# Attention order and filler placement in a hybrid convolution and attention layer

**Profile.** How to read it: one execution, slowest core, us unless ns; L and a number is a source line. 1 busy time by engine, 2 the same in 40 slices (tenths; PEclk the granted TensorE clock), 3 DMA queues, 4 the chain that set the end, 5 groups by cost and what they waited for, 6 DMA issues and landing times.

```text
span 1120.5 us, 15917 instructions
## 1 busy us (share of the span) xinstructions
PE 1090.4 (97%) x5569; PEld 904.4 (81%) x5569; DVE 791.6 (71%) x1243; ACT 475.7 (42%) x830; POOL 153.0 (14%) x256
## 2 busy tenths in 40 slices
PE   9999999998878999999999999999999999999997
PEld 7888877877767788888888888888888888888886
DVE  6878887546566567786878787777777777555584
ACT  6532252365645755663322323222323257444441
POOL 3300000001011112211122112211211120000031
PEclk9999999999999999999999999999999999999999
DMA  7332213550001255342464446444634689777632
GB/s 277 104 125 60 74 59 113 178 180 20 20 1 57 72 193 188 133 130 93 162 215 159 142 129 215 142 128 162 200 118 143 218 312 375 239 230 226 217 115 83
DMA packets 117334, 168.30 MB, mean 150 GB/s; under 512 B 7880, under 2 KB 73432, under 8 KB 117280
## 3 DMA queue, kind: packets, MB, share of 16 engines
q1 hardware_dynamic: 99648, 107.50, 29.9%
q0 software_dynamic: 16464, 55.89, 14.1%
q10 hardware_dynamic: 1168, 4.20, 1.0%
HBM read 121.65 MB, written 49.04 MB: 152 GB/s over the span
## 4 chain that ended last, share of the span: by engine, by line
PE 69%; DVE 2%; issue 1%; ACT 1%; POOL 0%; DVEq 0%; POOLq 0%; ACTq 0%
PE psum L1344 34%; PE psum L1371 18%; PE psum L1228 8%; PE psum L935 5%; PE psum L978 2%; PE psum L924 1%; PE psum L959 1%; PE psum L949 0%; POOL rst L768 0%; PE psum L1065 0%; DVE arena L2109 0%; DVE arena L2387 0%; ACT arena L1625 0%; DVE osq L2377 0%; DVE arena L2292 0%
## 5 line engine op out<-in xcount | busy, mean ns | idle before, releaser
L1344 PE MATMUL psum<-arena_r,ws 128*128 128x512 f32 x960 | 224.1, 389 | 0.0
L1344 PEld LDWEIGHTS psum<-arena_r,ws 128*128 128x128 f32 x960 | 180.2, 188 | 37.4
L1344 PE MATMUL psum<-hT,ws 128*128 128x512 f32 x720 | 169.9, 389 | 0.0
L1344 PEld LDWEIGHTS psum<-hT,ws 128*128 128x128 f32 x720 | 135.1, 188 | 28.0
L1371 PE MATMUL psum<-hT 128*128 128x512 f32 (+1 forms) x600 | 135.2, 385 | 0.0
L1371 PEld LDWEIGHTS psum<-hT 128*128 128x128 f32 x600 | 111.3, 188 | 22.5
L2541 DVE TENSOR_TENSOR misc<-misc,psum 128x512 f32<-128x512 f32 x100 | 68.6, 686 | 48.3 <-PE psum L1344 46.0
L935 PE MATMUL psum<-hT,ws 128*128 128x512 f32 (+1 forms) x432 | 96.6, 375 | 0.0
L1184 PE MATMUL psum<-arena_r,ws 128*128 128x512 f32 x372 | 86.8, 389 | 0.0
L935 PEld LDWEIGHTS psum<-hT,ws 128*128 128x128 f32 x432 | 72.8, 189 | 15.2 <-issue 1.9
L1836 ACT ACTIVATE ws<-o_raw 128x512 fp32r<-128x512 f32 x40 | 25.1, 628 | 138.9 <-DVE o_raw L2519 138.4
(11 more groups left out here) (275 smaller groups left out, 1576.7 us busy)
## 6 DMA issues: line engine op xcount, KB each, us to landing
raw<-in_w_ffn_in SPq DMA_DIRECT2D x44, 512.0 KB, 4.3
act_scratch<-arena POOLq DMA_DIRECT2D x77, 256.0 KB, 3.2
raw<-in_w_in SPq DMA_DIRECT2D x22, 512.0 KB, 4.0
arena<-in_w_ffn_out POOLq DMA_DIRECT2D x22, 512.0 KB, 5.6
arena<-act_scratch SPq DMA_DIRECT2D x38, 256.0 KB, 3.5
arena<-in_x SPq DMA_DIRECT2D x16, 512.0 KB, 5.8
raw<-in_w_out SPq DMA_DIRECT2D x16, 512.0 KB, 3.5
raw<-act_scratch SPq DMA_DIRECT2D x26, 256.0 KB, 3.4
```

The source lines that it names most:

```text
L1344: last = mm(blocks(bank), w[:, k * P:(k + 1) * P], b_operand(i, part, k), start=fresh_bank and k == 0 and w is hi and part == 0, stop=k == ...
```

**Timings so far.**

| what | value |
|---|---|
| median of 3 runs (lowest to highest) | 1123.98 us (1120.89 to 1124.05) |
| profiled execution, its time and its span | 1122.27 us, 1120.5 us |
| TensorE busy over the span | 1090.4 us, 97% |
| DVE busy, ACT busy | 791.6 us, 475.7 us |
| TensorE busy from 240 to 300 us, granted clock | 54.42 of 60 us, 0.97 |
| TensorE busy from 300 to 330 us, granted clock | 26.61 of 30 us, 1.00 |
| TensorE busy from 330 to 360 us, granted clock | 23.23 of 30 us, 0.94 |
| TensorE busy from 360 to 390 us, granted clock | 28.57 of 30 us, 1.00 |
| TensorE busy from 390 to 900 us | 510 of 510 us |
| eight transposes (L959) started at 329.70 us, and at 337.17 us | 1.04 us, 1.97 us |

**Reference program.**

```python
h = rms_norm(x, g_pre_mix[l])
proj = jnp.einsum('bsd,dp->bsp', h, w_in[l])
hc, bg, cg, q, k, v = jnp.split(proj, 6, axis=-1)
y_conv = short_gated_conv(hc, bg, cg, w_conv[l])          # 3 taps, 512 channels
y_attn = chunked_band_attention(q, k, v, rel_bias[l])     # 8 heads of 64, chunks of 64, 8 chunks to the left
y = jnp.concatenate([group_rms_norm(y_conv, g_conv_out[l], CONV_GROUPS),
                     group_rms_norm(y_attn, g_attn_out[l], N_HEADS)], axis=-1)
y = jnp.einsum('bsm,md->bsd', y, w_out[l])
...
```

**Change tried.** Six things change. In FILLS one piece of each pair of heads moves: from step 5 to step 2 in pairs 0, 1 and 3, from step 7 to step 2 in pair 2; in pair 3 one of the two pieces of step 8 goes behind the transposes there and the other ahead of them. In step 3 the piece now comes ahead of the product with the values. All pairs score tiles 0 and 1 together in step 0. On DVE the copy of the output (copy_o) comes ahead of the drained half, the three convolution taps of the last group are spread over three steps behind the other work of a step, and the low part of the next weight chunk (low_in) comes one step later. On TensorE the turning back of the last two tiles of a pair comes ahead of the waits for the exponential. In the front rounds three single instructions change place. No arithmetic is added or removed.

```diff
--- before.py
+++ after.py
@@ -507,9 +507,9 @@
 
         def scored(t, s):
 
-            if s == 2 or s == 0 and 0 < t < LAST:
+            if s in (0, 2):
                 return (s, s + 1)
-            return () if s == 3 or s == 1 and 0 < t < LAST else (s,) if s < NT else ()
+            return () if s in (1, 3) else (s,) if s < NT else ()
 
         def unit(t, u):
 
@@ -521,7 +521,7 @@
 
         LAST = PAIRS - 1
         AHEAD = 4
-        FILLS = [[0, 1, 0, 1, 1, 1, 1, 0, 2], [0, 1, 0, 1, 1, 1, 1, 0, 2], [0, 1, 0, 1, 1, 1, 1, 1, 1], [0, 1, 0, 1, 1, 1, 1, 0, 2]]
+        FILLS = [[0, 1, 1, 1, 1, 0, 1, 0, 2], [0, 1, 1, 1, 1, 0, 1, 0, 2], [0, 1, 1, 1, 1, 1, 1, 0, 1], [0, 1, 1, 1, 1, 0, 1, 0, 1, 1]]
 
         def pieces_ahead(t, s):
             return AHEAD + sum(map(sum, FILLS[:t])) + sum(FILLS[t][:s])
@@ -531,11 +531,16 @@
         def step_of(q):
 
             return next((STEPS * t + s for t in range(PAIRS) for s in range(STEPS)
-                         if pieces_ahead(t, s) <= q < pieces_ahead(t, s) + FILLS[t][s]), -1)
+                         if pieces_ahead(t, s) <= q < pieces_ahead(t, s) + FILLS[t][s]),
+                        -1 if q < AHEAD else STEPS * PAIRS - 1)
 
         def halves_done(t, s):
 
             return [h for h in range(2 * FILLED) if max(step_of(4 * h + 3), 0) == STEPS * t + s]
+
+        def taps_done(t, s):
+
+            return [n for n in range(TAPS) if step_of(8 * CG + 7) + n + 1 == STEPS * t + s]
 
         def chunks_next(t, s):
 
@@ -1014,16 +1019,23 @@
                     piece(q)
 
             def step(t, s):
+                if s == 0 and t > 0:
+                    fill(t, s)
                 if s == 0:
-                    fill(t, s)
                     pe.wait_ge(qk_ready, t * 2 + 2)
                 if scored(t, s):
                     if unit(t, s) > 0:
                         pe.wait_ge(biased, unit(t, 2 * s))
                     for i in scored(t, s):
                         scores(t, i)
+                if s == 0 and t == 0:
+                    fill(t, s)
                 if s == 0 and t > 0:
                     output(t - 1, NT - 2)
+                if s == 0:
+                    return
+                if s == 3:
+                    fill(t, s)
                 if s == 3 and t == 0:
                     pe.wait_ge(v_back, 64)
                 if s in (3, 5, 7):
@@ -1031,10 +1043,10 @@
                 if s == NT and t == LAST:
                     pe.wait_ge(biased, PAIRS * UNITS)
                     transpose_o(t, PP[1])
-                if s == 0:
-                    return
-                if s < NT or t < LAST:
+                if s != 3:
                     fill(t, s)
+                if s == 1 and t > 0:
+                    turn_back(t - 1, NT - 2)
                 pe.wait_ge(exp_done, unit(t, 2 * s))
                 if s > 1:
                     pe.wait_ge(pT_act, tile(t, s - 1))
@@ -1042,14 +1054,12 @@
                     pe.wait_ge(conv_mixed, mixed(LAST - 1))
                 if s == 2 and t > 1:
                     pe.wait_ge(oT_read, t - 1)
-                if s == 1 and t > 0:
-                    turn_back(t - 1, NT - 2)
                 transpose_p(t, s - 1)
                 if s == 1 and t > 1:
                     pe.wait_ge(tile_free, tile(t - 1, NT - 2) + 2)
                     transpose_o(t - 1, OT_BANKS)
                 if s == NT and t == LAST:
-                    fill(t, s)
+                    fill(t, NT + 1)
                     output(t, NT - 2)
 
             def copied(t, i):
@@ -1197,7 +1207,7 @@
                                   start=(part == CR), stop=(part == CU))
                 last.then_inc(conv_stat, 1)
 
-            behind = {(4, 2): 0, (5, 0): 1, (5, 5): 2}
+            behind = {(4, 2): 0, (5, 1): 1, (5, 5): 2}
             for n in range(FRONT):
                 for i in FRONT_ORDER[n]:
                     front_multiply(n, i)
@@ -1583,7 +1593,7 @@
             front_high(5, 0), conv_roots(0, PP[2]), square_y(1), high_sq(1)
             for i in range(1, 7):
                 front_high(5, i)
-            conv_roots(1, PP[2]), front_copy_first(5), square_y(2)
+            front_copy_first(5), conv_roots(1, PP[2]), square_y(2)
             front_high(6, 0), stage_c11(5), high_sq(2)
             front_high(6, 1), front_high(6, 2), conv_roots(2, PP[2])
             for i in range(3, 7):
@@ -2214,11 +2224,11 @@
                 front_low(n + 1, 1), front_low(n + 1, 2), front_low(n + 1, 3)
                 make_c21(n, tiles_of(k_row, 0), 0)
                 if n == 5:
+                    dve.wait_ge(conv_stored[0], 16)
+                bank_sum(n, 6, tiles_of(q_row, 1), blocks(u2), blocks(BANK[3]), c12_made)
+                if n == 5:
                     mix_row(2)
                 front_low(n + 1, 4), front_low(n + 1, 5)
-                if n == 5:
-                    dve.wait_ge(conv_stored[0], 16)
-                bank_sum(n, 6, tiles_of(q_row, 1), blocks(u2), blocks(BANK[3]), c12_made)
                 front_low(n + 1, 6)
 
             n = FRONT - 1
@@ -2308,8 +2318,6 @@
                 for h in halves_done(t, s):
                     if h // 2 >= CG:
                         read_half(h // 2, h % 2)
-                        if h == 2 * CG + 1:
-                            tap(LAST, 0), tap(LAST, 1), tap(LAST, 2)
 
             def step(t, s):
                 more = t < LAST
@@ -2318,19 +2326,19 @@
                 if t == 0 and s == 1:
                     dve.wait_ge(conv_stored[2], 16)
                     dve.wait_ge(qk_stored, 32 * (FRONT_PAIRS - 1))
+                if s == 0 or s == NT and more:
+                    drain(t, s)
                 if s == NT and more:
                     low_k(t)
-                if s == 0:
-                    drain(t, s)
                 if s < NT:
                     add_bias(t, 2 * s)
                     add_bias(t, 2 * s + 1)
-                if 0 < s < NT:
-                    drain(t, s)
                 if s == 0 and t > 0:
                     copy_o(t - 1, NT - 2)
                 if s in (3, 5, 7):
                     copy_o(t, s - 3)
+                if 0 < s < NT:
+                    drain(t, s)
                 if s == NT and not more:
                     o_finish(t, PP[1])
                 if s > 4:
@@ -2348,21 +2356,20 @@
                     read_o(t, 0)
                 if s in (5, 7):
                     read_o(t, s - 3)
+                for n in taps_done(t, s):
+                    tap(LAST, n)
                 if s == 7 and more:
                     low_q(t)
                 if s == 7 and not more:
                     split_out_a(0)
                     low(OUT0 + 1, out_slot(0), 0)
-                for g in chunks_next(t, s):
+                for g in chunks_next(t, s - 1):
                     low_in(g)
                 if s < NT:
                     return
                 if not more:
                     low(OUT0 + 2, out_slot(1), 1)
                     copy_o(t, NT - 2)
-                else:
-                    drain(t, s)
-                if not more:
                     drain(t, s)
                     split_out_a(1)
                     read_o(t, NT - 2)
```

**Estimate beforehand.** TensorE was taken to bound the kernel, so only its idle time in the attention could be won: gains of 13.5 us less 4 us given back, 9.5 us under the median, 1114.5 us, range 1109.5 to 1120 us.

**Outcome.** The kernel now needs 1.2% less time.

The change took 1109.28 us (median of 4 runs, 1108.45 to 1110.07) against 1122.86 us for the kernel before (median of 4 runs, 1120.89 to 1124.05). The ratio is 0.9881 (95% interval 0.9861 to 0.9900), 13.6 us less. The forecast was 1114.5 us with a range from 1109.5 us, so the time lies 0.2 us under the range. The forecast counted 9.5 us from the 1123.98 us of three runs; the gain of 13.6 us is counted from the median of four.

A forecast was written before the change was run, and what follows sets the result against it.

The forecast's parts named there:

- the wait behind the taps: Step 7 of pair 2: turning back's 3.85 us wait for a copy behind three taps nearly all goes, plus 1.5 us clock.
- slower clock: Clock loss behind two waits in pair 2: 1.5 us after step 7's, about 1 us after the one at its start.
- wait at the start of pair 2: Scores waited 2.37 us for the keys' low part; moving the next chunk's low part later wins 2 us.
- the wait behind the low chunk: Low part of next chunk one step later: 2 us and about 1 us clock at pair 2's start, 1.5 us in pair 0.
- the piece ahead of the value product in step 3: Step 3: the 1.66 us piece covers 1.1 us waits for ACT's copy, winning 2.5 us over the pairs.
- the costs: Freed-tile waits grow about 1 us in each of three pairs, turning back may wait 0.3 us each time; 4 us back.
- wait of turning back in pair 0: Pair 0: the remaining 1.7 us wait, put on the next chunk's low part, gives 1.5 us.
- waits in step 3, pairs 1 to 3: Value product's 1.1 us waits for ACT's copy, covered by the piece now ahead: 2.5 us over the pairs.
- end of pair 3 and front rounds: Changes at the end of pair 3 and in the front rounds may give 1 us.
- freed tile and turning back: Waits for the freed tile and of turning back right after a product grow, giving back 4 us.
- The slower side: Bare steps 5 and 7 wait over 2 us in every pair, dropping the clock: 1127 us; slower by over 0.3%, chance 0.05.

**Why the prediction was right in its mechanism and too small in its size.**

**The main cause is DVE's order.** DVE works through its list strictly in turn, so an operation that nobody is waiting for, or that itself waits, holds up what TensorE needs next. With DVE's attention order alone changed (copies ahead of drained halves, taps spread out, low weight chunks a step later), the kernel took 1114.4 us against 1122.5 us: 8.1 us of the 13.6 us. With the three taps put back together into the changed kernel, where they hold up another copy, it took 1113.5 us, and with the low weight chunk put back a step earlier 1114.5 us, 4.2 and 5.2 us above the change's 1109.3 us. The Trainium skill has DVE's queue in the same way: "ACT/DVE are strict FIFO" (TensorE: Matmul & The Clock Gate, section "Architectural detail: the array is 16× 32×32, not 1× 128×128"). The trace agrees: in the kernel before, the copy that turning back waited for (turning back is TensorE's transpose of a finished product, once DVE has copied it) started 0.09 us after the last of the taps had ended (334.11 against 331.42 + 2.60). The copy ahead of the drained half was not tried by itself.

**Right: the wait behind the taps.** The prediction put 3.85 us of wait and 1.5 us of slower clock on the taps ahead of the copy in step 7 of pair 2. That wait is gone. Pair 2 as a whole became 7.04 us shorter, 3.76 us of idle time and 3.28 us of busy time at a clock of 0.92 before and 1.00 after; the busy part also holds what the wait at the start of pair 2 had cost in clock.

**Right: the wait behind the low chunk.** The prediction took 2 us of wait and 1 us of clock from the start of pair 2, and 1.5 us from pair 0. The waits fell from 2.37 to 0.28 us and from 1.68 us to nothing. With the low chunk back in its old step the scores waited 2.35 us at the start of pair 2 and 2.14 us in pair 0.

**Half right: the piece ahead of the value product in step 3.** It does cover the waits for ACT's copy there, as forecast: 2.89 us before in pairs 1 to 3, none after. But it was forecast to win 2.5 us, and with the piece put back behind the product the kernel took 1109.2 us, the time of the change. What it wins in step 3 it loses for the most part in step 5.

**The step that failed: the costs.** The prediction gave back 4 us: 1 us more in each of three pairs of the wait in step 5, where the value product needs a tile that the normalisation of the pair before sets free, and 0.3 us at each turning back. The wait for the freed tile grew by 1.75 us in all, from 2.57 to 4.32 us, and turning back did not wait at all. That the piece lengthens this wait was right: with the piece put back behind the product it is 2.0 us shorter. Its size was not. The chain that frees the tile runs through DVE and the 2.92 us of GpSimd's factors, and the prediction held that it hardly gets shorter. In pair 2 it does: before, the half that DVE drains stood ahead of this chain, and the new filler table moves it a step earlier, so that pair 2 waits 1.22 us against 1.20 us. With the old filler table put back into the change it waited 1.94 us there, with DVE's order alone changed 1.67 us.

**The sum, term by term.** What the rows of the two profiled executions show for each term, in us; the terms of the gains as written add up to 13.35, which the prediction put as 13.5.

| term | forecast | measured |
|---|---|---|
| wait behind the taps | 3.85 | 3.85 |
| wait at the start of pair 2 | 2 | 2.09 |
| wait of turning back in pair 0 | 1.5 | 1.68 |
| waits in step 3, pairs 1 to 3 | 2.5 | 2.89 |
| slower clock (measured: busy time in the attention) | 2.5 | 4.40 |
| end of pair 3 and front rounds | 1 | 0.6 |
| freed tile and turning back | -4 | -1.75 |
| waits gone that the sum leaves out | 0 | 3.04 |
| new waits at other places | 0 | -3.06 |
| sum | 9.5 | 13.7 of the 13.8 us between the spans |

The costs and the busy time make the difference: 2.25 us less was given back, and 1.9 us more of busy time went. Of the busy time 3.28 us are in pair 2, where the clock had fallen; for the other 1.1 us, at a clock of 1.00 both times, no run shows a cause. The two kinds of wait that were not counted cancel by luck. Gone without having been counted are a wait for the bias and one for the values in pair 0 (1.14 and 0.73 us), one of turning back in pair 2 (0.64 us) and one for ACT at the start of pair 3 (0.53 us). New are waits of 0.38 us in pair 0, of 0.44, 0.53 and 0.90 us in pair 2, and 0.81 us more in pair 3, where the third tap now stands ahead of a copy that TensorE's transposes need (1.18 us; 0.37 us before, and with the taps together again). With tiles scored one by one again 1.37 us of wait for the bias in pair 0 returned, and the time rose by 0.8 us, which the runs don't tell from nothing.

**What else is in the remaining 5 us.** From DVE's order alone to the whole change the profiled spans differ by 6.7 us, more than the medians (5.2 us), since one profile caught a slower and the other a faster execution: 0.8 us in the front rounds, 1.8 us in pair 0, 1.1 us in pair 2, 3.0 us in pair 3. The 3.0 us are in the main a wait of 2.43 us and the slower matmuls behind it, as the last tap stood ahead of a bias of pair 3 there. In the whole change that wait does not arise, but no single part removes it: with the filler table put back it was 1.04 us, with the piece behind the product 0.7 us, with tiles scored one by one it was gone. None of these three alone cost over 0.8 us. They stand in for one another, and the 5 us can't be divided among them by these runs. The three moves in the front rounds, turning back ahead of the waits for the exponential and the parting of the last two pieces were not tried by themselves; the stretch up to the end of the front rounds is 0.55 us shorter.

**The slower side did not come.** The prediction feared that bare steps 5 and 7 would wait over 2 us in every pair and lower the clock each time. The waits for the freed tile were 1.17, 1.22 and 1.93 us, and the granted clock of the attention stayed at 1.00 in the profiled execution. Two other executions of the change took some 1.4 us longer at a mean clock of 0.997, against 0.998 and 0.999 in the faster two, so a fall in some executions is not excluded.

**What to carry to other kernels.**

On an engine that serves another in strict order, look for operations ahead of a bias or copy that have no reader soon, above all those that wait for a third engine, and move them one step back or spread them; here that was worth 8 us of 1123 us with no work removed. Before filler work is moved ahead of a wait, look at which chain runs in its shadow: a piece can hide one wait and lay bare another of the same size. Undoing parts one at a time shows which are needed, and putting one in alone shows what it brings; the two need not add up.

**What the runs showed of the hardware.**

A wait of TensorE of about 2 us can cost more than itself, but does not always. The granted clock was 0.89 from 290 to 305 us and from 335 to 350 us in the kernel before, behind waits of 2.37 and 3.85 us; eight transposes took 1.97 us there and 1.04 us elsewhere, which is about the ratio of the clock's two levels, 1.2 and 2.4 GHz. It also fell after a wait of 2.73 us with the taps put back together (0.50 from 320 to 325 us, the lower level), after one of 2.43 us with DVE's order alone changed and after one of 1.94 us with the filler table put back, but not after 1.93 us in the changed kernel, nor after 2.14 and 2.35 us in the profiled execution with the low weight chunk put back. So the length of the wait did not decide it in these runs. Timeline of TensorE with the filler table put back, from the value product of step 5 in pair 2:

```profile
307.16 0.88 PE L983 MATMUL psum<-misc,arena 128*64 128x128 f32 x12 [1.94 <-DVE o_raw L2291]
307.84 1.47 PE L983 MATMUL psum<-arena 128*64 128x128 f32 x16
309.23 2.82 PE L940 MATMUL psum<-hT,ws 128*128 128x512 f32 x6
311.89 1.04 PE L964 MATMUL psum<-ident,misc 128*128 128x128 f32 x8
```

The first products after the wait run at full speed (0.88 us, as in the kernel before), the next are slow (1.47 us against 1.07 us), the six matmuls of the piece took 2.82 us against 1.66 us elsewhere, and the transposes behind it, with 1.04 us, are at full speed again. The Trainium skill (TensorE: Matmul & The Clock Gate, section "What's actually happening") has the array's clock at 1.2 GHz after idling and at 2.4 GHz when busy. The traces agree with both levels, as the 0.50 and the 1.00 above show.

Executions of one kernel differ in the same way. The kernel before took 1120.30 us in the execution with a mean granted clock of 0.999, and 1123.59 to 1123.81 us in the three at 0.994. With the low weight chunk put back it is less clear: 1112.70 us at 0.998 in the profiled execution, 1114.37 and 1114.60 us at 0.997, but 1114.58 us at 0.998 as well. So falls of the clock go with the slower executions of the kernel before; that they make all of the spread is not shown.
